# Six of eight slabs of a transformer-block kernel: x turned into columns in 32 by 32 squares on VectorE instead of on TensorE

**Trace summary.** The page is one execution under the profiler, slowest core; times in us unless marked ns, Lnnn a source line. Parts: engine busy times, 40 slices in busy tenths (PEclk is TensorE's granted clock), DMA queues, the critical chain, the costliest instruction groups (busy, mean ns, idle before and its releaser), DMA issues.

```text
span 716.0 us, 12429 instructions; the slowest of 8 cores (712.5 to 716.0 us)
## 1 busy us (share of the span) xinstructions
PE 693.3 (97%) x5095; PEld 663.7 (93%) x5095; DVE 458.9 (64%) x938; ACT 275.6 (38%) x444; POOL 33.2 (5%) x61
## 2 busy tenths in 40 slices
PE   6999999999999999999999999999999999999993
PEld 3899999999999999999988888889899999999993
DVE  5798676757585874356768776776655555554445
ACT  3655152525242425225344334543643333333220
POOL 1010000000000000020210000000000000000003
PEclk9999999999999999999999999999999999999997
DMA  8862221221213101425888758845257555555401
GB/s 214 235 204 85 64 80 50 81 64 58 69 56 115 56 12 56 138 63 172 177 169 163 143 113 186 224 151 199 66 170 243 177 177 177 184 181 177 166 1 60
DMA packets 67576, 92.64 MB, mean 129 GB/s; under 512 B 34400, under 2 KB 57208, under 8 KB 61632
## 3 DMA queue, kind: packets, MB, share of 16 engines
q1 hardware_dynamic: 65248, 84.69, 41.3%
q10 hardware_dynamic: 2272, 7.16, 3.3%
HBM read 76.72 MB, written 13.15 MB: 126 GB/s over the span
## 4 chain that ended last, share of the span: by engine, by line
PE 88%; DVE 5%; ACT 3%; DMA 1%; issue 1%; POOL 0%; POOLq 0%; ACTq 0%; DVEq 0%
PE psum L868 23%; PE psum L869 23%; PE psum L870 23%; PE psum L1033 6%; PE psum L1014 2%; PE psum L828 2%; PE psum L949 2%; PE psum L1015 2%; PE psum L915 1%; PE psum L932 1%; DMA xb<-in_x_win 1%; PE psum L1155 1%; PE psum L838 1%; DMA w_raw<-in_w_ch 1%; PE psum L1071 1%
## 5 line engine op out<-in xcount | busy, mean ns | idle before, releaser
L2001 DVE TENSOR_TENSOR s_lo<-s_raw,s_hi 128x2048 fp32r<-128x2048 f32 x37 | 84.8, 2292 | 73.1 <-ACT s_hi L1509 72.9
L1509 ACT ACTIVATE s_hi<-s_raw 128x2048 fp32r<-128x2048 f32 x35 | 67.0, 1915 | 112.3 <-PE psum L870 112.3
L868 PE MATMUL psum<-h_hi,s_hi 128*128 128x264 f32 x352 | 100.8, 286 | 0.0
L869 PE MATMUL psum<-h_lo,s_hi 128*128 128x264 f32 x352 | 100.7, 286 | 0.0
L870 PE MATMUL psum<-h_hi,s_lo 128*128 128x264 f32 x352 | 100.4, 285 | 0.0
L868 PE MATMUL psum<-hT_hi,wx_hi 128*128 128x256 f32 (+1 forms) x320 | 94.0, 294 | 1.7 <-DVE hT_lo L1801 1.1
L870 PE MATMUL psum<-hT_hi,wx_lo 128*128 128x256 f32 (+1 forms) x320 | 91.8, 287 | 0.0
L869 PE MATMUL psum<-hT_lo,wx_hi 128*128 128x256 f32 (+1 forms) x320 | 91.8, 287 | 0.0
L868 PE MATMUL psum<-hT_hi,wk_hi 128*128 128x256 f32 (+2 forms) x248 | 74.3, 300 | 0.0
L869 PE MATMUL psum<-hT_lo,wk_hi 128*128 128x256 f32 (+2 forms) x248 | 72.5, 292 | 0.0
L870 PE MATMUL psum<-hT_hi,wk_lo 128*128 128x256 f32 (+2 forms) x248 | 72.5, 292 | 0.0
(11 more groups left out here) (295 smaller groups left out, 1537.6 us busy)
## 6 DMA issues: line engine op xcount, KB each, us to landing
s_raw<-in_w_stream SPq DMA_DIRECT2D x37, 1024.0 KB, 4.9
xb<-in_x_win ACTq DMA_DIRECT2D x13, 512.0 KB, 3.5
w_raw<-in_w_ch SPq DMA_DIRECT2D x10, 512.0 KB, 3.9
kB<-k_hi_ch SPq DMA_DIRECT2D x6, 592.0 KB
kA<-k_hi_ch SPq DMA_DIRECT2D x6, 592.0 KB, 6.8
kA<-k_lo_ch SPq DMA_DIRECT2D x6, 592.0 KB, 8.9
v_heads<-v_stage SPq DMA_DIRECT2D x16, 192.0 KB, 2.4
k_hi_ch<-kst_hi SPq DMA_DIRECT2D x8, 384.0 KB, 2.6
```

Of the source, the lines that this page charges most:

```text
L868: pe.matmul(out, lhs[0], rhs[0], start=first, stop=False)
L869: pe.matmul(out, lhs[0], rhs[1], start=False, stop=False)
L1509: a.activation(s_hi[u % HR][:, :, :], s_raw[u % RR][:, :, :], ACT.Copy).then_inc(s_hi_done, 1)
L2001: v.tensor_tensor(s_lo[u % HR][:, :, :], s_raw[u % RR][:, :, :], raw_view(s_hi[u % HR][:, :, :]), ALU.subtract).then_inc(s_lo_done, 1)
```

**Starting point.**

| what | value |
|---|---|
| time, median of 3 runs | 719.49 us (718.87 to 733.26) |
| profiled execution: its time | 717.83 us |
| profiled execution: span of its slowest core | 716.0 us (eight cores: 712.5 to 716.0) |
| TensorE matmul busy | 693.3 us (97%) |
| VectorE busy | 458.9 us (64%) |
| ScalarE busy | 275.6 us (38%) |
| GpSimd busy | 33.2 us (5%) |
| share of TensorE in the chain that ended last | 88% |
| DMA packets | 67576, 92.64 MB; 34400 of them under 512 B |

**Computes.**

```python
def layer_norm(x, g, b):
    mu = jnp.mean(x, axis=-1, keepdims=True)
    var = jnp.mean(jnp.square(x - mu), axis=-1, keepdims=True)
    return (x - mu) * lax.rsqrt(var + LN_EPS) * g + b

h = layer_norm(x, ln_in_g, ln_in_b)                   # x: 2048 x 1024 prompt rows, 64 sample rows
proj = jnp.einsum('bld,de->ble', h, w_in)             # contracts the 1024 columns of h
u, q, k, v, f_raw, z, xbc, dt_raw = jnp.split(proj, SPLIT_POINTS, axis=-1)
...
```

**Patch.** For slabs 2 to 7 a second copy of x is loaded, straight in squares: partition q*32 + i holds, for the 8 rows i*8 .. i*8+7, the columns k*128 + q*32 .. +31 of all eight blocks k, so each run in memory is 32 floats. VectorE subtracts the row mean and multiplies by the row scale (8 instructions of 256 columns), turns the squares (2 transposes of 1024 columns), multiplies by gain and adds bias as columns (8 instructions of 256 columns) and subtracts for hT_lo (2 of 1024 columns); ScalarE copies hT_hi (2 of 1024 columns). The moments are still taken from rows of x, a slab earlier than before; their means and scales are stored to memory and read back in the squares' order by GpSimd's DMA queue. The squares have one buffer: the load for slab s + 2 is issued when slab s + 1 is turned. The rows of the last two tiles, which later stages need, are normed as rows too, after the last group of slab 6. The buffer of squares lies where the raw weights of the later units were staged; their first two loads move from slab 5 to the end of slab 6, and the buffer of cache_k moves. Several semaphores are merged.

```diff
+    row_stats = nc.dram_tensor("row_stats", [SLABS, TPS, P, 2], F32).ap()
+    hT_raw = put("hT_raw", "hT", KT * 576 * 4, [P, KT, 576])
+    xq = put("x_squares", "raw", 0, [P, SLAB // SQ, KT, SQ])
+    mr = put("means_and_scales", "cv", at, [P, SLAB // SQ, 2])
...
 # SyncE
+        def squares_load(s):
+            x = t["x_win"][s * SLAB:(s + 1) * SLAB].rearrange("(i r) (k q j) -> q i r k j", i=SQ, q=P // SQ, j=SQ)
+            for q in range(P // SQ):
+                sp.dma_start(xq[q * SQ:(q + 1) * SQ, :, :, :], x[q]).then_inc(squares_in, 16)
...
+        squares_load(BLOCK_SLABS)
         sp.wait_ge(zeros_done, 1)
...
         for s in range(SLABS):
+            if 0 < s < OWN - 1:
+                sp.wait_ge(turned, 2 * s)
+                squares_load(s + 2)
...
-                if (s, kind, i) == (5, "v", 10):
+                if (s, kind, i) == (OWN - 1, "v", 13):
+                    sp.wait_ge(turned, 2 * (SLABS - BLOCK_SLABS))
                     for u in range(2):
                         w_load(sp, PREFIX_UNITS + u)
...
 # GpSimd
+        def stats_round(s):
+            n = s - BLOCK_SLABS
+            pool.wait_ge(rstd_done, TPS * s + TPS)
+            g.dma_start(row_stats[s].rearrange("t p c -> p t c"), rm[:, TPS * n:TPS * n + TPS, :]).then_inc(stat_out, 16)
+            pool.wait_ge(stat_out, 16 * (n + 1))
+            if n:
+                pool.wait_ge(turned, 2 * n)
+            for q in range(P // SQ):
+                g.dma_start(mr[q * SQ:(q + 1) * SQ, :, :],
+                            row_stats[s].rearrange("t p c -> (t p) c").rearrange("(i r) c -> i r c", i=SQ)).then_inc(mr_in, 16)
...
 # TensorE
         for s in range(SLABS):
             if s >= BLOCK_SLABS:
-                pe.wait_ge(h_lo, slab_tiles(s)[-1] + 1 - BLOCK_TILES)
+                pe.wait_ge(block_lo, KT * (s + 1))
...
-                if 0 < s < OWN and pos == 3:
-                    transposes(TPS * (s + 1))
-                if 0 < s < OWN and pos == 6:
-                    transposes(TPS * (s + 1) + 1)
...
 # ScalarE
+        def cols_high(s, blocks):
+            if blocks[0] == 0:
+                act.wait_ge(full, GROUP[(s - 2,) + slab_groups(s - 2)[-1]] + 1)
+            act.wait_ge(scaled, KT * (s - BLOCK_SLABS) + blocks[-1] + 1)
+            a.activation(hT_hi[:, blocks[0]:blocks[-1] + 1, cols_of(s)], hT_raw[:, blocks[0]:blocks[-1] + 1, cols_of(s)],
+                         ACT.Copy).then_inc(block_hi, len(blocks))
...
+                if 0 < s < OWN and pos in (5, 6):
+                    cols_high(s + 1, COL_HALVES[pos - 5])
-                if 0 < s < OWN and pos == 3:
-                    h_high(TPS * (s + 1))
-                if 0 < s < OWN and pos == 6:
-                    h_high(TPS * (s + 1) + 1)
...
 # VectorE
+        def squares_normed(s, part):
+            n = s - BLOCK_SLABS + 1
+            if part == 0:
+                dve.wait_ge(squares_in, 16 * (P // SQ) * n)
+                dve.wait_ge(mr_in, 16 * (P // SQ) * n)
+            for r in SQ_HALVES[part]:
+                ch.done(v.tensor_scalar(xq[:, r, :, :], xq[:, r, :, :], mr[:, r, 0:1], mr[:, r, 1:2], ALU.subtract, ALU.mult))
+
+        def squares_turned(s):
+            dve.wait_ge(full, GROUP[(s - 2,) + slab_groups(s - 2)[-1]] + 1)
+            ch.step(v.tensor_scalar(norm_cols[:, s, :, :], norm_cols[:, SLABS, :, :], real[:, s:s + 1], None, ALU.mult))
+            for part in SQ_HALVES:
+                r0, r1 = part[0], part[-1] + 1
+                v.transpose(hT_raw[:, :, cols_of(s)].rearrange("p k (i r) -> p r k i", i=SQ)[:, r0:r1, :, :], xq[:, r0:r1, :, :]).then_inc(turned, 1)
+
+        def cols_scaled(s):
+            dve.wait_ge(turned, 2 * (s - BLOCK_SLABS + 1))
+            for b in range(KT):
+                h = hT_raw[:, b, cols_of(s)]
+                v.tensor_scalar(h, h, norm_cols[:, s, 0, b:b + 1], norm_cols[:, s, 1, b:b + 1], ALU.mult, ALU.add).then_inc(scaled, 1)
+
+        def cols_low(s, blocks):
+            b0, b1, c = blocks[0], blocks[-1] + 1, cols_of(s)
+            dve.wait_ge(block_hi, KT * s + b1)
+            dve.wait_ge(scaled, KT * (s - BLOCK_SLABS) + b1)
+            v.tensor_tensor(hT_lo[:, b0:b1, c], hT_raw[:, b0:b1, c], raw_view(hT_hi[:, b0:b1, c]),
+                            ALU.subtract).then_inc(block_lo, len(blocks))
...
         for s in range(SLABS):
-            if 0 < s < OWN:
-                norm_a(TPS * (s + 1))
+            if s == 1:
+                norm_moments(BLOCK_TILES)
+                norm_moments(BLOCK_TILES + 1)
+            elif s < OWN - 1 and s:
+                norm_moments(TPS * (s + 2))
+                norm_moments(TPS * (s + 2) + 1)
+            if 1 < s < OWN:
+                squares_normed(s + 1, 0)
             for pos, (kind, i) in enumerate(slab_groups(s)):
...
+                if s == 1 and pos == 2:
+                    norm_moments(TPS * (s + 2))
+                    norm_moments(TPS * (s + 2) + 1)
+                if 1 < s < OWN and pos == 2:
+                    squares_normed(s + 1, 1)
+                    squares_turned(s + 1)
...
+                if s == 1 and pos == 5:
+                    squares_normed(s + 1, 0)
+                    squares_normed(s + 1, 1)
+                    squares_turned(s + 1)
+                if 0 < s < OWN and pos == 5:
+                    cols_scaled(s + 1)
+                if 0 < s < OWN and pos in (6, 7):
+                    cols_low(s + 1, COL_HALVES[pos - 6])
...
+                if s == OWN - 1 and pos == 9:
+                    for tile in (TILES - 3, TILES - 2):
+                        norm_gain(tile)
+                        norm_b(tile)
```

More of the change, by code:

```diff
@@ L148 @@
 BLOCK_TILES, BLOCKS = BLOCK_SLABS * TPS, BLOCK_SLABS * KT
+NORMED = SLABS * KT
+SQ = 32
+COL_HALVES = (range(0, KT // 2), range(KT // 2, KT))
+SQ_HALVES = (range(0, 4), range(4, 8))
+H_COUNT = {SAMPLE_T: BLOCK_TILES + 1, TILES - 3: BLOCK_TILES + 2, TILES - 2: BLOCK_TILES + 3}
 BLOCK_BANK = ((3, 4, 5, 6, 7, 1, 2, 3), (3, 4, 5, 6, 7, 3, 4, 5))
@@ L280, in build @@
     xrs = put("xrs", "xrs", 0, [P, CB, CHIST + DEC])
-    ck = [put(f"cache_k{i}", "raw", i * FOX_W * 4, [P, FOX_W]) for i in range(2)]
+    ck = [put(f"cache_k{i}", "xr", 5 * 336 * 4 + i * FOX_W * 4, [P, FOX_W]) for i in range(2)]
+    hT_raw = put("hT_raw", "hT", KT * 576 * 4, [P, KT, 576])
+    xq = put("x_squares", "raw", 0, [P, SLAB // SQ, KT, SQ])
     cv = put("cv", "cv", 0, [P, CB, MIX])
@@ L299, in build @@
     h0 = (put("h0", "cv", 0, [P, KT, SLAB]), put("h1", "xwbt", 0, [P, 5, SLAB]))
-    norm_cols = put("norm_cols", "cv", KT * SLAB * 4, [P, BLOCK_SLABS, 2, KT])
+    norm_cols = put("norm_cols", "cv", KT * SLAB * 4, [P, SLABS + 1, 2, KT])
+    at = KT * SLAB * 4 + (SLABS + 1) * 2 * KT * 4
+    mr = put("means_and_scales", "cv", at, [P, SLAB // SQ, 2])
+    rm = put("row_moments", "cv", at + SLAB // SQ * 8, [P, SAMPLE_T - BLOCK_TILES, 2])
     norm_rows = put("norm_rows", "kst", 0, [2 * KT, P])
@@ L405, in build @@
     norm_rows_tr, norm_cols_done = sem("norm_rows_transposed"), sem("norm_columns_done")
-    norm_in, late_in, consts_in, conv_hist_in, pool_hist_in = (sem("norm_and_late_consts_in"), sem("scan_consts_in"), sem("consts_in"),
-                                                              sem("conv_history_in"), sem("pool_history_in"))
+    norm_in, late_in, consts_in, conv_hist_in = (sem("norm_and_late_consts_in"), sem("pool_history_and_scan_consts_in"), sem("consts_in"),
+                                                 sem("conv_history_in"))
+    squares_in, stat_out, turned, scaled = sem("x_squares_and_stats_in"), sem("row_stats_stored"), sem("x_squares_turned"), sem("cols_scaled")
     x_in = [sem(f"x_rows{i}_in") for i in range(3)]
@@ L424, in build @@
     ck_in, ckv_out = [sem(f"cache_k{i}_in") for i in range(2)], sem("cache_k_stored")
[L425 to L428, removed]
+    ends_kept = sem("ends_kept")
+    c_mm, c_sum, c_neg, c_rows, c_out = sem("c_products"), sem("c_summed"), sem("c_negated"), sem("c_split"), sem("c_stored")
+    mr_in = sem("means_and_scales_in")
+    lf_in = sem("cache_logf_and_ln_ffn_in")
     sets_clear = sem("head_sets_cleared")
@@ L477, in slab_cols, with cols_of @@
         return slice(SLAB - (HALO if wide else 0), SLAB + MIX)
+    def cols_of(s):
+        return slice((s % 2) * SLAB, (s % 2) * SLAB + SLAB)
     def weight(u):
@@ L515, in build, with moments_at @@
     HI = {g: n for n, g in enumerate(g for g in GROUPS if g[1] in ("k", "q", "ck"))}
+    def moments_at(tile):
+        return rm[:, tile - BLOCK_TILES, :] if BLOCK_TILES <= tile < SAMPLE_T else mv[:, tile % 3, :]
     def rows_bank(tile):
@@ L757, in norm @@
             pool.wait_ge(moments, tile + 1)
-            g.tensor_tensor(rstd[0:r, k:k + 1], mv[0:r, k, 1:2], half[0:r, 0:1], ALU.pow).then_inc(rstd_done, 1)
+            own = moments_at(tile)
+            to = own[0:r, 1:2] if BLOCK_TILES <= tile < SAMPLE_T else rstd[0:r, k:k + 1]
```

(54 more changed lines are left out.)

50 lines of the change are left out of this document (22 added, 28 removed).

**Outcome.** The edit cost 0.71% of the run time.

The changed kernel took 1.0071 [1.0038, 1.0104] times the time of the kernel before: 5.1 us more on 719.5, slightly slower and far inside 2%. It was forecast at 712 us, that is 0.990.

A forecast was written before the change was run, and what follows sets the result against it. The prediction took TensorE to bound slabs 1 to 6, busy 35.95 of 36 us. From 719.5 us it took 10.4 us of transposes and added about 3 us for stalls: 712 us, range 706 to 730.

The forecast's parts named there:

- the statistics' way through GpSimd's queue: Means and scales stored and read back through GpSimd's queue: has a slab of time and should hide.
- About 3 us for stalls: Term added to the kernel's total for stalls, with a first stall expected in slab 2: about 3 us.
- Twelve bursts of eight transposes: Removed from TensorE in slabs 1 to 6: 0.87 us each, 10.4 us in all, the most the change can give.
- VectorE's new work: VectorE per slab: gains 11.7 us, loses 7.7 us, rises to some 28 us of 34, so it still fits.
- Packets of 128 B are the danger: Load of squares, 8192 packets a slab: 30 to 50 ns each, 15 to 26 us per slab on sixteen engines.
- The rival at 745 us: 128 B packets cost the earlier mean or more; load and turning take 42 us, five slabs stretch; over 2% slower: chance 0.18.
- A first stall of some microseconds, in slab 2: Slab 2 stalls some microseconds because slab 3's squares are asked for only after slab 2's are turned, late in slab 1.

The follow-up runs named there:

- the last experiment: Changed kernel with slab 2's means and scales input at start, its squares normed and turned earlier in slab 1: 0.9938 of the kernel before, mean span 707.3 us.

**Why the prediction was wrong.**

**The main cause.** The bursts of transposes that went saved 10.4 us, and two stands of TensorE in and behind slab 1 cost more. In slab 1 the statistics (means and scales) that norm the squares of slab 2 are first computed and first used in the same slab: ready at 61.4 us, wanted at 70.7 us, there at 78.5 us, because a store of 5 us and loads of 9 us lie between. VectorE stood 7.9 us for them (4.9 to 11.3 us on the eight cores), TensorE 6.4 us for the low part of k that VectorE made behind them. With arbitrary numbers of the same form loaded in their place at the start, and the four loads behind the store left out, the mean span of the eight cores fell from 719.0 to 711.5 us, and the ratio to the kernel before from 1.0071 [1.0038, 1.0104] to 0.9963 [0.9931, 0.9996]. That is the difference between slower and faster.

**The failed step** was the prediction's sentence that the statistics' way through GpSimd's queue has a slab of time and should hide. It holds from slab 3 on, where the moments are taken a slab ahead and no core waits for them. The sentence fits the general form of the loop; the diff has lines of its own for slab 1, where two tiles' moments come at its start and the squares at position 5, and this start of the pipeline had 9.3 us, not 34. And the way itself was never given a price.

**The second part** was not in the sum either: in slab 1 the norm, turn and scale of the squares run in one piece of 9.8 us ahead of the low part of k, and so of the gates. With the statistics there TensorE still stood 1.4 + 2.9 us and then ran at half clock for some 2 us; the step between the tiles at the end of slab 1, 20.8 us undisturbed, took 25.3 to 27.9 us on the eight cores. Taking away the moments of four tiles as well changed nothing (mean span 711.9 against 711.5 us; that step 26.3 to 27.6 us), while norming and turning at two earlier places, with the moments left in, gave 4.2 us (707.3 us; ratio 0.9938 [0.9922, 0.9954]; that step 22.2 to 22.4 us). So the place of this work counts for 4.2 us and the four moments for nothing. That the amount of work never counts is not shown: with the squares at the earlier places VectorE worked from 55 to 92 us without a gap of over 0.3 us on the core read, and no run took work away there. What is left to the bound (the kernel before less the bursts, 704.7 us of mean span) is 2.6 us, 1.6 of them one stand.

**The half clock** added to both: behind the stands of 6.4 and 2.9 us TensorE ran 5 us at 0.50 and 3 us at 0.54 of its clock, 3.9 us that no sum of waits shows. Stands and clock make 13.2 us, against 10.4 us saved; the mean span of the eight cores rose by 3.9 us. "About 3 us for stalls" was the term of the sum that was mis-sized: it measured 13.2 us on this core.

Point by point:

- *Twelve bursts of eight transposes are 10.4 us, all on the path.* Right: nine tiles from slab 2 on came 7.9 us sooner, 0.88 us a burst against 0.87 read from the gap in the kernel before.
- *VectorE's new work is 11.7 us a slab, its total some 28.* Right in the sum (28.9 us), with one term off: the transposes took 2.12 us each and not 1.3, which the scalings made up for, 2.7 us for eight where eight times 0.41 was counted. According to the Trainium skill ("Vector Engine (DVE) Microarchitecture Reference", section 3.8, the reshape front-end), the transposing mode sustains one element per cycle and lane. This transposition took 2.12 us for 1024 float32 columns against 1.23 us for the subtraction of the same size, so the trace does not agree for it as it stands; but it also writes its output 8 floats apart, which the subtraction does not, and no run separates the turning from the strided write.
- *Packets of 128 B are the danger, 30 to 50 ns each.* Wrong by two or more: 49536 more packets took 719 and 829 us more of engine time on the two cores read, 15 and 17 ns each, 7 to 9 us a slab on sixteen engines where 15 to 26 were estimated. The squares were never waited for. The rival at 745 us was built on a price of 56 ns or more and fell with it; its 42 us a slab were added up too low besides, as 28.7 us for the packets, 9 of before and 7 of turning make 45.
- *A first stall of some microseconds, in slab 2, because slab 3's squares are asked for late.* A stall of the right kind was looked for one slab too late and with the wrong cause: it came in slab 1, for 2 KB of statistics, and slab 3's squares were there in time on all cores.
- *What the squares do to others* was not asked. The row loads' landing went from 3.6 to 8.3 us at the median, and the statistics shared the queues with them: with two row loads moved out of their way they landed after 3.8 us instead of 9.2, and the mean span was 2.0 us shorter, which the ratio (1.0064 [1.0030, 1.0098]) does not show. By the Trainium skill ("DMA: Bandwidth & Descriptors", section on the anatomy of one DMA through GpSimd) such a small transfer takes about 2.0 us plus its bytes; the quickest here took 1.8 us, the disturbed ones 9.3. The same page, section "Queues, rings and completion order", says that each DMA engine takes turns between queue rows packet by packet; the moved row loads agree with that as far as they go.

What stays open: how much of the store's 5 us is the transfer itself, why it took 11 us when the moments were taken in slab 0, and the 1 us between the last experiment and the bound that no stand explains.

**What to carry to other kernels.**

When work of a pipeline is moved a stage ahead, walk its first stage by itself: the loop's steady state may have a whole stage of slack where the first round has none, and a store to memory and back must get a price there (16 us here for 2 KB). A stand of TensorE can cost more than its length, so two stands in one slab ate the savings of twelve bursts; and where in its program a waited-for engine does the new work can count more than how much of it there is. Times of two executions are compared from a mark in each, since cores do not start alike. A big load that nothing waits for is still to be judged by the small transfers beside it.

**What was not expected of the hardware.**

- 128-byte packets of float32 from memory cost 15 to 17 ns of engine time each (the difference of the kernels after and before, spread over the added packets), while the mean packet of a slab before cost 56.
- A store and four loads of 2 KB in all, issued by GpSimd, took 5.3 + 9.2 us beside 1 MB of row loads; the loads of the same kind for later slabs landed in 2.2 to 6.5 us. One store took 11 us.
- VectorE's transpose of 128x1024 float32 into a strided output takes 2.12 us, 1.7 times an elementwise pass of that size with a contiguous output, while eight scalings of 256 columns back to back take 2.67 us.
- The granted clock fell to 0.50 and 0.54 behind stands of 6.4 and 2.9 us, and stayed at 1.00 behind stands of 1.4 to 1.6 us on all eight cores. Behind 2.9 us it does not always fall: in one execution, with the statistics there from the start, six cores stood 2.9 us, and on four of them it fell to 0.50 while two kept 1.00.
